# Moving the first tap of the short convolution from VectorE to ScalarE

**Trace summary.** One profiled execution on the slowest core, in us unless ns is written; L12 is line 12 of the kernel. 1 busy time (PEld: TensorE's weight loads), 2 busy tenths in 40 slices (PEclk: granted clock), 3 DMA queues, 4 the chain that ended last, 5 costly groups with the idle time before them and its releaser, 6 DMA issues.

```text
span 830.0 us, 13653 instructions; the slowest of 8 cores (825.6 to 830.0 us)
## 1 busy us (share of the span) xinstructions
PE 802.1 (97%) x4425; PEld 404.5 (49%) x4425; DVE 370.7 (45%) x704; ACT 206.0 (25%) x443; POOL 181.0 (22%) x295
## 2 busy tenths in 40 slices
PE   5999989899989999999999999999999999999996
PEld 2455544444444444444555554444444465564553
DVE  1636876887884687331322322222411422322323
ACT  4165343324242323211011011111211211211212
POOL 5733535435433443100110100000000100000001
PEclk9999999999999999999999999999999999999998
DMA  8999673945847879998898984650400130400301
GB/s 202 179 193 227 172 143 102 302 140 139 247 114 140 179 191 221 191 200 165 197 168 218 178 165 154 113 178 26 172 5 1 77 102 1 136 18 26 127 1 76
DMA packets 98229, 115.92 MB, mean 140 GB/s; under 512 B 44529, under 2 KB 73329, under 8 KB 98162
## 3 DMA queue, kind: packets, MB, share of 16 engines
q1 hardware_dynamic: 59330, 73.11, 31.4%
q0 software_dynamic: 33792, 28.31, 24.3%
q10 hardware_dynamic: 5040, 13.63, 4.5%
HBM read 95.84 MB, written 35.72 MB: 159 GB/s over the span
## 4 chain that ended last, share of the span: by engine, by line
PE 86%; DMA 4%; DVE 3%; issue 3%; POOL 2%; ACT 1%; ACTq 0%; DVEq 0%; SPq 0%; POOLq 0%
PE pb L492 61%; PE pb L672 19%; DMA w_in<-w_in 2%; DMA qkT<-qk_tok 1%; DMA xr<-x 1%; PE pb L549 1%; PE pT L509 1%; DVE oT L864 0%; DVE Ccp L873 0%; PE pb L500 0%; POOL qk_tok L1138 0%; PE pO L594 0%; PE pb L537 0%; DVE rm L911 0%; POOL grstd L1106 0%
## 5 line engine op out<-in xcount | busy, mean ns | idle before, releaser
L492 PE MATMUL pb<-h2T,gu 128*128 128x384 bf16 (+1 forms) x1760 | 326.2, 347 | 0.1
L492 PEld LDWEIGHTS pb<-h2T,gu 128*128 128x128 bf16 x1760 | 172.1, 98 | 152.0 <-issue 0.3
L1028 DVE TENSOR_TENSOR aT<-pb,sgg 128x384 bf16<-128x384 f32 (+1 forms) x110 | 67.1, 610 | 229.7 <-PE pb L492 228.9
L808 ACT ACTIVATE sgg<-pb 128x384 bf16<-128x384 f32 (+1 forms) x110 | 58.6, 532 | 314.0 <-PE pb L492 311.3
L492 PE MATMUL pb<-h1T,w_in 128*128 128x512 bf16 x512 | 118.0, 381 | 0.2 <-DVE oT L966 0.2
L672 PE MATMUL pb<-wdnB,aT 128*128 128x512 bf16 (+1 forms) x490 | 103.6, 373 | 0.0
L1092 POOL TENSOR_SCALAR ms<-ss 128x1 f32<-128x1 f32 x50 | 14.1, 282 | 374.6 <-ACT junk L685 373.7
L1036 DVE TENSOR_TENSOR xr<-pb,xr 128x512 f32<-128x512 f32 (+1 forms) x69 | 47.2, 684 | 105.6 <-PE pb L672 105.6
L492 PE MATMUL pb<-w_in,h1T 128*128 128x512 bf16 x336 | 80.7, 387 | 0.0
L492 PEld LDWEIGHTS pb<-h1T,w_in 128*128 128x128 bf16 x512 | 49.3, 98 | 55.5 <-issue 1.7
L672 PEld LDWEIGHTS pb<-wdnB,aT 128*128 128x128 bf16 x490 | 47.9, 98 | 54.7
(11 more groups left out here) (123 smaller groups left out, 593.0 us busy)
## 6 DMA issues: line engine op xcount, KB each, us to landing
xr<-x_s SPq DMA_DIRECT2D x34, 512.0 KB, 7.2
xr<-x SPq DMA_DIRECT2D x17, 512.0 KB, 5.1
x_s<-xr ACTq DMA_DIRECT2D x17, 512.0 KB, 5.3
x_s<-xr SPq DMA_DIRECT2D x17, 512.0 KB, 3.7
y<-xr SPq DMA_DIRECT2D x16, 512.0 KB, 2.9
xin<-x SPq DMA_DIRECT2D x14, 512.0 KB, 6.3
gu<-w_gate POOLq DMA_DIRECT2D x11, 512.0 KB, 8.8
gu<-w_up POOLq DMA_DIRECT2D x11, 512.0 KB, 13.0
```

The source lines that it names most:

```text
L492: ins = pe.matmul(bk[:, 0:N], lhsT=lhsT, rhs=rhs, start=(i == 0), stop=(i == len(chunks) - 1))
L808: act.activation(out=sgg[n % 2][:, 0:N], in_=bk[:, 0:N], func=AF.Silu).then_inc(free_sem(("f", g, fc, 0)), 1)
L1028: dve.tensor_tensor(out=aT[:, a_slot(g, fc), 0:N], in0=bk[:, 0:N], in1=sgg[FO[g, fc] % 2][:, 0:N], op=ALU.mult).then_inc(free_sem(("f", g, ...
```

**Starting point.**

| what | before |
|---|---|
| median of 3 runs | 829.52 us |
| the profiled execution | 831.57 us |
| its span on the slowest core (core 2) | 830.0 us |
| spans of the 8 cores | 825.6 to 830.0 us |
| PE busy | 802.1 us (97%) |
| DVE busy | 370.7 us (45%) |
| ACT busy | 206.0 us (25%) |
| POOL busy | 181.0 us (22%) |
| DVE busy, 200 to 240 us | 35.37 of 40 us |
| ACT busy, 200 to 240 us | 16.13 of 40 us |

**Computes.**

```python
def layer(x, conv_state, ret_state, pos0, ...):
    h = rmsnorm(x, norm1_g)
    proj = h @ w_in
    q, k, v, g, bg, cg, xt = jnp.split(proj, splits, axis=-1)
    ...
    u = cg * xt
    ext = jnp.concatenate([conv_state.astype(u.dtype), u], axis=1)
    conv_y = sum(conv_w[j] * ext[:, j:j + L] for j in range(CONV_K))   # CONV_K = 3
    conv_new = ext[:, L:]
    o_conv = bg * conv_y
    x = x + jnp.concatenate([o_ret, o_conv], axis=-1) @ w_out
    h2 = rmsnorm(x, norm2_g)
    x = x + (jax.nn.silu(h2 @ w_gate) * (h2 @ w_up)) @ w_down
```

**Modification.** For groups two to four (1 <= g <= 3) ScalarE computes Ccp = u[2:514] times the last tap's weight, in its walk of the list at the block's second C item, once the product u has been drained. VectorE no longer makes this first tap, and its two multiply-adds stand at the block's third C item, ahead of the wait for that item's bank; they wait for a new semaphore, tap_done. The copy of u's last two columns (halo, convP) stays at the second item. Group one and the sample tile are as before.

```diff
--- before.py
+++ after.py
@@ -405,7 +405,7 @@
         ag_done, convT_done, own = sem("ag_done"), sem("convT_done"), sem("dve_own")
 
         qk_done, vblk_done, gn_done, pool_own = sem("qk_done"), sem("vblk_done"), sem("gn_done"), sem("pool_own")
-        qz_done = sem("qz_done")
+        qz_done, tap_done = sem("qz_done"), sem("tap_done")
         last_done = sem("last_done")
         rs_done = [sem("rsx_done"), sem("rsh_done"), sem("rsy_done")]
 
@@ -753,6 +753,10 @@
                             drained(act, ("c", g - 1, cc, 2))
                         dst = Ccps[:, :, :] if g == 4 else Ccp[cc][:, :]
                         act.activation(out=dst, in_=bk[:, :], func=AF.Copy).then_inc(free_sem(("c", g, cc, 0)), 1)
+                    elif i == 1 and 0 < g < 4:
+                        drained(act, ("c", g, cc, 1))
+                        act.activation(out=Ccp[cc][:, :], in_=u[:, 2:514], func=AF.Copy,
+                                       scale=cwT[:, cc, 2:3]).then_inc(tap_done, 1)
                 elif stage == "R":
                     s, r = divmod(k, 5)
                     t = T[s]
@@ -865,9 +869,10 @@
                                                    in1=gate[:, h, cols(t)], op0=ALU.mult, op1=ALU.mult)
                 ins.then_inc(pt_free, 1)
 
-            def taps(out, src, cc, L):
-
-                mark(dve.tensor_scalar(out=out, in0=src(2), scalar1=cwT[:, cc, 2:3], scalar2=None, op0=ALU.mult))
+            def taps(out, src, cc, L, last=True):
+
+                if last:
+                    mark(dve.tensor_scalar(out=out, in0=src(2), scalar1=cwT[:, cc, 2:3], scalar2=None, op0=ALU.mult))
                 for j in (1, 0):
                     settle()
                     mark(dve.scalar_tensor_tensor(out=out, in0=src(j), scalar=cwT[:, cc, j:j + 1], in1=out,
@@ -949,7 +954,8 @@
                                           op=ALU.mult).then_inc(free_sem(("c", g, cc, 1)), 1)
                         drained(dve, ("c", g, cc, 1))
                         settle()
-                        taps(Ccp[cc][:, :], lambda j: u[:, j:j + 512], cc, 512)
+                        if g == 0:
+                            taps(Ccp[cc][:, :], lambda j: u[:, j:j + 512], cc, 512)
                         if g < 3:
                             mark(dve.tensor_copy(out=halo[:, cc, :], in_=u[:, 512:514]))
                         else:
@@ -959,6 +965,9 @@
                             else:
                                 mark(ins)
                     else:
+                        if g:
+                            dve.wait_ge(tap_done, 4 * g - 3 + cc)
+                            taps(Ccp[cc][:, :], lambda j: u[:, j:j + 512], cc, 512, last=False)
                         bk = filled(dve, ("c", g, cc, 2))
                         if g:
                             filled(dve, ("o", MIX[g - 1][-1], 1))
```

**After the run.** Change in run time: +0.62%.

The changed kernel takes 834.03 us (median of 6 runs, 833.18 to 837.83), the kernel before 829.52 us on the same runs. The ratio is 1.0062 with a 95% interval of 1.0045 to 1.0079: slower by 0.6%.

A forecast was written before the change was run, and what follows sets the result against it. TensorE was taken to set the pace in mixing, up to about 327 us, with VectorE close behind. The sum was 829.5 - 2.2 (waits returned) + 1.8 (late stall), or 829.1 us, range 827.2 to 831.3 us.

The forecast's parts named there:

- 2.2 us returned: Mixing part, to about 327 us: TensorE's waits behind VectorE's conv work shrink or vanish, returning 2.2 us in all.
- The wait of 0.9 us behind the residual add: TensorE's wait right after conv work on VectorE; should vanish with the multiply-adds moved behind the residual add.
- The wait of 1.2 us behind the masked scores: TensorE's wait right after conv work on VectorE; should lose about half.
- The late stall: Near mixing's end, ScalarE's tap follows the group norm; TensorE's wait grows from 0.6 to about 2.4 us, adding 1.8 us.
- ScalarE's price: Twelve passes added to ScalarE, some 0.6 us each by its copy of the same size, nearly all off the path.
- The rival named: ScalarE, waiting for u, delays its other drains; nothing is returned, the late stall stays: 831.3 us; no chance of its own given.

**Why the prediction was wrong.**

The prediction was 829.1 us, within 0.2% of before, with a range to 831.3 us; measured were 834.03 us, slower by 0.6%. The main cause of the outcome is that two of the twelve moved blocks delay a result that TensorE waits for, and that TensorE's clock falls to its lower level for longer or more often after these waits. Between two numbered weight loads of TensorE, on the median core, the first place (about 140 to 161 us) took 2.0 us longer and the second (about 305 to 356 us) 2.8 us longer, and the gain in between is 0.5 us. With these in the place of the forecast's terms the sum is 829.5 - 0.5 + 2.0 + 2.8, or 833.8 us. With these two blocks put back to the old form and the other ten moved, the kernel took 1.0000 of the time before (0.9979 to 1.0020); with these two alone moved, 1.0084 (1.0055 to 1.0114).

- **"With a few shorter ones I count 2.2 us returned."** The forecast counted on waits of TensorE behind VectorE going away. This step was wrong; 0.5 us came back. The wait of 0.9 us behind the residual add at about 228 us did vanish, but TensorE needs the next bank right after it, that of the product oT, which now stands behind the multiply-adds: a wait of 1.0 us (1.3 us on two cores) behind oT took its place, where 0.2 us had stood. Deferring work past one result that TensorE waits for puts it ahead of the next. The wait of 1.2 us behind the masked scores fell to 1.0 us, not by half.
- **The early place was not in the sum.** The prediction weighed the deferral only where it would help. At about 140 us, in the first block of group two, VectorE used to make all three taps and then sat idle for 4.40 us behind a load; the taps were free. Deferred, the two multiply-adds take 2.09 us in a burst that TensorE waits for, which gave TensorE a new wait of 0.9 to 1.5 us behind oT and on four cores a stretch of 6.6 us instead of some 3.2 us at a granted clock of 0.50. It cost 2.0 us on the median core; about 1.1 us of that is the wait, by the cores whose clock did not fall there (19.2 us in the mean before, 20.3 us after), and the rest went with the clock. The deferral alone, with the tap left on VectorE, kept this loss (21.7 us for the place, beside 21.8 us after and 19.8 us before), and putting this one block back took it away (19.8 us).
- **The late stall was right in place, cause and size; what followed it was left out of the sum.** Forecast was that ScalarE reaches the tap of group four's third block only behind the group norm, and that TensorE's wait of 0.6 us becomes about 2.4 us; it was 2.39 us on the slowest core and 1.7 to 2.4 us on the eight. Making the tap ahead of the group norm, with nothing else changed, brought the wait to 0.4 us or less, and putting this block back brought it to 0.6 us or less, so it is the place in ScalarE's order and not the handing over. Missing from the sum was the clock: after the longer wait TensorE's granted clock fell to 0.50 on four of eight cores, worth another 1.6 us there; on the four cores that kept their clock the loss was 2.0 us. The term was 1.8 us and measured 2.8 us on the median core.
- **ScalarE's price was a little off.** The forecast took the tap for as long as the copy of the same size, 0.60 us; it took 0.72 us. The Trainium skill, "ScalarE: Activation LUTs", section "What ACT_TABLE_LOAD costs", gives 186 ns + 0.833 ns an element for an activation with immediate operands and about 93 ns more for a pointer operand, by which an estimate for 512 elements is 613 and 706 ns; the 0.60 and 0.72 us of the trace agree with both within 0.02 us. It changed nothing that mattered.
- **The rival named, that ScalarE's waits for u hold back its other drains in every block, was not the cause.** Ten moved blocks cost nothing that can be measured (1.0000 of the time before, 0.9979 to 1.0020).

ScalarE starting nothing behind a waiting instruction is seen in the late place, where u was ready at 317.46 us and the tap started at 319.63 us, behind the group norm that waited for GpSimd. The Trainium skill, "Perfetto Trace Analysis", section "Per-engine timelines", says that ScalarE and VectorE are strict FIFO; the trace agrees.

What stays open: why the clock fell on some cores and not on others. After the late wait it fell on cores with waits of 1.7 to 2.4 us and held on cores with waits of 1.7 to 2.3 us, so the one wait's length does not decide it. Nor does it take a wait behind VectorE: with only the late block put back, one core waited 2.31 us for a load at about 307 us and its clock fell right there, while another, with the tap ahead of the group norm, waited 2.42 us for a load at about 312 us and kept its clock. Open too is why two moved blocks alone came out no faster than all twelve (1.0084 beside 1.0062): the intervals overlap.

**What to carry to other kernels.**

Work that an engine does just ahead of a wait is free there, and deferring it puts it into the burst behind the wait; look at each instance of a repeated block in the trace, since ten of twelve here cost nothing that could be measured and two made the whole loss. When work goes to a less busy engine, read what stands ahead of it in that engine's order: a share of busy time of 26% did not help a tap that stood behind a group norm. And price a new wait of TensorE above its own length where the trace shows the granted clock falling after waits of that size.

**What the runs showed of the hardware that was not expected.**

A wait of TensorE cost more than its length. After waits of 1.7 to 2.4 us in the last part of mixing, four of eight cores ran for about 3.4 us at a granted clock of 0.50 (1.2 GHz), 1.6 us more than on the other four; over the three kernels with this long wait (1.7 us or more on each core) it was 12 of 24 cores, and over the five where the wait was 0.9 us or less, none of 40 at that place. At about 150 us a further wait of 0.9 to 1.5 us, which on three of the four cores began after the clock had fallen, went with a stretch of some 6.6 us there, where the four cores that fell at that place before the change came back after about 3.4 us. Over the five kernels with this block moved, 29 of 40 cores had that long stretch; over the three with it as before, none of 24 had.
